# First-stage routing queries in three products, and TensorE takes the last v row

## The edit

In stage 0 the queries are made in three products, of heads 0-1 (256 columns), 2-5 (512) and 6-7 (256); each is followed by its own transposes and scores. The 256-column weights come in one load of 1 MB each instead of two halves. The third product's scores go to the bank of the first, and TensorE waits for head 1's indices before it writes them. The heads are still routed in groups of 1, 1, 2, 2 and 2. Stages 1 to 3 stay at two products.

In the last stage TensorE's v rows are picks 3, 7, ..., 127 instead of 1, 5, ..., 125, 32 either way, and VectorE's last row is 126. The sum of TensorE's part into the residual, and the mean square, are done in two halves of 512 columns, the first as soon as TensorE's first half is ready, and the two mean squares are then added. The final product and the store of both tiles are in halves too.

```diff
@@ -66,6 +66,9 @@
 PQT0 = PQR0 + 1
 USES = PQR0 + 4
 
+FIRST_QUERIES = ((0, 2), (2, 6), (6, 8))
+EXTRA_USES = 2
+
 
 
 
@@ -74,7 +77,8 @@
            ("bk", (BKR,), BANK), ("bv", (BV,), BANK)]
           + [(("gate", g), (GATES[g],), BANK) for g in range(GATE_CHUNKS)]
           + [(name, (BR0 + 2 * i, BR0 + 2 * i + 1), BANK) for i, name in enumerate(("wa", "wb", "wc"))]
-          + [(("wo", i), (WO0 + i,), BANK) for i in range(2)] + [(("pq", i), (PQR0 + 2 * i,), BANK) for i in range(2)])
+          + [(("wo", i), (WO0 + i,), BANK) for i in range(2)]
+          + [(("pq of", i), (PQR0 + 2 * i,), (h1 - h0) * P) for i, (h0, h1) in enumerate(FIRST_QUERIES)])
 DOUBLE = ([("c", (PC,), C_WIDTH), ("aqk", (AQR, AKR), 384), ("av", (AV,), 384), ("bqk", (BQR, BKR), BANK),
            ("bv", (BV,), BANK), (("gate", 0), (G0,), BANK), (("gate", 1), (G1,), BANK),
            (("gates", 2), (G2, G3), BANK), (("gates", 4), (G4, G5), BANK)]
@@ -87,6 +91,8 @@
 
 
 def parts_of(name):
+    if WIDTH_OF[name] == 2 * P:
+        return 1
     return 2 if name in BRANCHES else 2 * len(USES_OF[name])
 
 
@@ -138,7 +144,7 @@
 GATE_PARTS = (1, 2, 3, 4, 5, 6, 7, 8)
 
 PE_LIST = tuple(range(48, PICKS, 2))
-PE_LAST = tuple(range(1, PICKS, 4))
+PE_LAST = tuple(range(3, PICKS, 4))
 
 IN_ROUTE = (2, 3, 3)
 DIAGS = 8
...
@@ -283,7 +290,7 @@
             return acc if s == 0 and g % 2 else sc
 
         def route_banks(s, buf):
-            if buf == 0:
+            if buf != 1:
                 return sc[:, 0:BANK], sc[:, BANK:2 * BANK]
             return (psT, psO) if s == 0 else proj
 
...
@@ -334,15 +341,28 @@
         gelu_ready = mark("gelu_ready", 1)
         coef_ready = mark("coef_ready", 1)
         fin_mean, fin_root, fin_row = sem("fin_mean"), sem("fin_root"), sem("fin_row")
+
+        pe_half_sum = sem("pe_half_sum")
         out_written = sem("out_written")
         dve_done = sem("dve_done")
 
+        def use_at(s, use):
+            return s * USES + (EXTRA_USES if s > 0 else 0) + use
+
         def bank_of(s, use):
-            return (s * USES + use) % 2
+            return use_at(s, use) % 2
 
         def freed(s, use):
 
-            return (s * USES + use) // 2 + 1
+            return use_at(s, use) // 2 + 1
+
+        def queries(s):
+
+
+            return FIRST_QUERIES if s == 0 else ((0, 4), (4, 8))
+
+        def queries_with(s, head):
+            return [h0 <= head < h1 for h0, h1 in queries(s)].index(True)
 
         def w_slot(s, name, part, kc, width):
 
...
@@ -501,9 +522,11 @@
             sp.wait_ge(h2_copied.sem, h2_copied.at(STAGES - 1))
             sp.dma_start(gffn[:, :], bcast(g_final)).then_inc(gfinal_in, 16)
             for t in range(TILES):
-                sp.wait_ge(fin_row, t + 1)
-                sp.dma_start(out[t], final_dst(t)).then_inc(out_written, 16)
-            sp.wait_ge(out_written, 16 * TILES)
+                for half in range(2):
+                    cols = slice(half * BANK, (half + 1) * BANK)
+                    sp.wait_ge(fin_row, 2 * t + half + 1)
+                    sp.dma_start(out[t][:, cols], final_dst(t)[:, cols]).then_inc(out_written, 16)
+            sp.wait_ge(out_written, 16 * 2 * TILES)
 
 
         @block.gpsimd
@@ -691,9 +714,9 @@
                 if s == 0:
                     root(1, 0, 1)
                 act.wait_ge(rms_ready.sem, rms_ready.at(s, 1))
-                for i in range(2):
-                    evac(s, PQR0 + 2 * i, rowtmp[:, i, :], scale=rms[:, 1:2])
-                    evac(s, PQT0 + 2 * i, pqT[:, 4 * i:4 * i + 4, :])
+                for i, (h0, h1) in enumerate(queries(s)):
+                    evac(s, PQR0 + 2 * i, rowtmp[:, i % 2, 0:(h1 - h0) * P], scale=rms[:, 1:2])
+                    evac(s, PQT0 + 2 * i, pqT[:, h0:h1, :])
                 if s > 0:
 
                     act.wait_ge(route_ready.sem, route_ready.at(s, 1))
@@ -746,7 +769,7 @@
                 dve.wait_ge(rows_used, n)
                 x = xs[:, s % TILES, :]
                 before = x if k == 0 else acc[:, :]
-                after = x if k == PICKS - 1 else acc[:, :]
+                after = x if k == dve_picks(s, 1)[-1] else acc[:, :]
                 V.scalar_tensor_tensor(out=after, in0=rows[:, slot, :], scalar=coef[:, k:k + 1],
                                        in1=before, op0=ALU.mult, op1=ALU.add).then_inc(rows_used, 1)
 
@@ -1054,12 +1077,12 @@
 
             def route(s, first, n, steps, counts):
 
-                buf = first // (HEADS // 2)
+                buf = queries_with(s, first)
                 picks = slice(first * TOPK, (first + n) * TOPK)
                 dve.wait_ge(route_ready.sem, route_ready.at(s, buf))
                 for hh in range(n):
                     lists = [(first + hh) * 2 + p for p in range(2)]
-                    at = (first + hh) % (HEADS // 2) * KEYS
+                    at = (first + hh - queries(s)[buf][0]) * KEYS
                     raws = [route_banks(s, buf)[p][:, at:at + KEYS] for p in range(2)]
                     for j, raw in zip(lists, raws):
                         noted(V.max(tops[:, j, 0:8], raw))
@@ -1141,14 +1164,32 @@
 
                 mean_square(stat[:, 0:1], xs[:, t, :], final_dst(t), D).then_inc(fin_mean, 1)
 
+            def last_sums():
+
+                t = TILES - 1
+                dve.wait_ge(rows_used, dve_rows(STAGES, 0))
+                for half in range(2):
+                    if half == 0:
+                        dve.wait_ge(pe_half_sum, 1)
+                    else:
+                        dve.wait_ge(pe_rows_used, pe_rows(STAGES))
+                    xh = xs[:, t, half * BANK:(half + 1) * BANK]
+                    V.tensor_tensor(xh, vsum[half][:, :], xh, ALU.add).then_inc(pe_sum_used, 1)
+                    dve.wait_ge(pe_sum_used, 2 * (STAGES - 1) + half + 1)
+                    noted(mean_square(stat[:, 2 + half:3 + half], xh, final_dst(t)[:, half * BANK:(half + 1) * BANK], D))
+                settle()
+                V.tensor_tensor(stat[:, 0:1], stat[:, 2:3], stat[:, 3:4], ALU.add).then_inc(fin_mean, 1)
+
             def final_rows(t):
 
                 if t == 0:
                     dve.wait_ge(gfinal_in, 16)
                 dve.wait_ge(fin_root, t + 1)
                 link(V.reciprocal(stat[:, 8:9], stat[:, 4:5]))
-                V.scalar_tensor_tensor(out=final_dst(t), in0=xs[:, t, :], scalar=stat[:, 8:9], in1=gffn[:, :],
-                                       op0=ALU.mult, op1=ALU.mult).then_inc(fin_row, 1)
+                for half in range(2):
+                    cols = slice(half * BANK, (half + 1) * BANK)
+                    V.scalar_tensor_tensor(out=final_dst(t)[:, cols], in0=xs[:, t, cols], scalar=stat[:, 8:9],
+                                           in1=gffn[:, cols], op0=ALU.mult, op1=ALU.mult).then_inc(fin_row, 1)
 
 
             V.memset(headrow[:, :], 0.0).then_inc(headrow_zero, 1)
@@ -1173,8 +1214,7 @@
             adds.part(44)
             final_rows(0)
             adds.rest()
-            adds.sums()
-            final_mean(1)
+            last_sums()
             final_rows(1)
 
 
@@ -1398,16 +1438,18 @@
                     transposes(s, H2T0 + i, [xs[:, s % TILES, c * P:(c + 1) * P] for c in range(4 * i, 4 * i + 4)])
                 for i in range(2):
                     evacuated(s, H2T0 + i)
-                for buf in range(2):
-                    row_chunk(s, ("pq", buf))
-                    turned(s, PQR0 + 2 * buf, PQT0 + 2 * buf, buf, 4)
+                for buf, (h0, h1) in enumerate(queries(s)):
+                    row_chunk(s, ("pq of" if s == 0 else "pq", buf))
+                    turned(s, PQR0 + 2 * buf, PQT0 + 2 * buf, buf % 2, h1 - h0)
                     evacuated(s, PQT0 + 2 * buf)
-                    for hh in range(4):
-                        h = 4 * buf + hh
+                    if buf == 2:
+
+                        pe.wait_ge(index_ready.sem, index_ready.at(s, FIRST_QUERIES[0][1] - 1))
+                    for h in range(h0, h1):
                         for p in range(2):
                             half = slice(p * HD, (p + 1) * HD)
                             bank = route_banks(s, buf)[p]
-                            last = nc.tensor.matmul(bank[:, hh * KEYS:(hh + 1) * KEYS], pqT[half, h, :],
+                            last = nc.tensor.matmul(bank[:, (h - h0) * KEYS:(h - h0 + 1) * KEYS], pqT[half, h, :],
                                                     keys[half, h, :], start=True, stop=True)
                     last.then_inc(route_ready.sem, 1)
 
@@ -1422,6 +1464,8 @@
                         last = nc.tensor.matmul(vsum[half][:, :], diags[:, j % DIAGS, :],
                                                 rows[:, slot, half * BANK:(half + 1) * BANK],
                                                 start=(j == 0), stop=(j == len(pe_picks(s)) - 1))
+                        if s == STAGES - 1 and j == len(pe_picks(s)) - 1 and half == 0:
+                            last.then_inc(pe_half_sum, 1)
```

(19 more changed lines are left out.)

## What the kernel has to compute

```python
def peer_ffn(h, w_q, sub_keys, u, v_e):
    q = (h @ w_q).reshape(bsz, seq, PEER_HEADS, 2, PEER_KEY_DIM // 2)
    scores = jnp.einsum('bshpd,hpkd->bshpk', q, sub_keys).astype(jnp.float32)
    top_s, top_i = lax.top_k(scores, PEER_TOPK)
    cand = top_s[..., 0, :, None] + top_s[..., 1, None, :]
    best_s, best_c = lax.top_k(cand.reshape(bsz, seq, PEER_HEADS, PEER_TOPK * PEER_TOPK), PEER_TOPK)
    ...
    idx = i1 * PEER_KEYS + i2
    gate = jax.nn.softmax(best_s, axis=-1).astype(h.dtype)
    ...
        act = jax.nn.gelu(jnp.einsum('tkd,td->tk', u[ic], xc), approximate=False)
        return jnp.einsum('tk,tkd->td', gc * act, v_e[ic])

def reference(...):
    for l in range(DEPTH):
        ...
        h2 = rmsnorm(x, g_ffn[l])
        x = x + peer_ffn(h2, w_peer_q[l], peer_sub_keys[l], peer_u[l], peer_v[l])
    return rmsnorm(x, g_final)
```

## The kernel as it stood

| | before |
|---|---|
| time, median of 3 runs | 1824.36 us (1823.73 to 1824.94) |
| the profiled execution's own time | 1822.29 us |
| its span | 1820.5 us |
| TensorE, VectorE, ScalarE, GpSimd busy | 1112.1, 1457.7, 241.7, 980.1 us |
| bytes moved | 703.07 MB, mean 386 GB/s |
| chain that ended last, by engine | DMA 43%, VectorE 34%, TensorE 11%, no wait seen 5%, GpSimd 4% |

### One profiled run, no edit

One profiled execution on the slowest core, in us unless ns is written; L12 is line 12 of the kernel. 1 busy time (PEld: TensorE's weight loads), 2 busy tenths in 40 slices (PEclk: granted clock), 3 DMA queues, 4 the chain that ended last, 5 costly groups with the idle time before them and its releaser, 6 DMA issues.

```text
span 1820.5 us, 11088 instructions
## 1 busy us (share of the span) xinstructions
PE 1112.1 (61%) x2767; PEld 496.0 (27%) x2767; DVE 1457.7 (80%) x2817; ACT 241.7 (13%) x541; POOL 980.1 (54%) x1028
## 2 busy tenths in 40 slices
PE   8988773656767676672777767665577730004554
PEld 4444421332322232231332233333332210001111
DVE  1134999998779983888978996589889999997777
ACT  1230111121011001112011100211201100001010
POOL 0000536665447662555546675355556777777773
PEclk9989887877889898865889988977779975557788
DMA  9946999999999999999999999999999999999997
GB/s 326 333 173 235 367 401 400 409 405 407 403 406 410 395 390 402 409 406 408 406 404 409 387 380 404 405 409 404 408 404 409 409 376 410 409 410 409 410 410 289
DMA packets 220307, 703.07 MB, mean 386 GB/s; under 512 B 19682, under 2 KB 32818, under 8 KB 220244
## 3 DMA queue, kind: packets, MB, share of 16 engines
q0 software_dynamic: 147456, 536.94, 74.6%
q1 hardware_dynamic: 72787, 165.43, 24.5%
HBM read 700.97 MB, written 1.32 MB: 386 GB/s over the span
## 4 chain that ended last, share of the span: by engine, by line
DMA 43%; DVE 34%; PE 11%; issue 5%; POOL 4%; SPq 2%; ACT 1%; DVEq 0%; POOLq 0%; ACTq 0%
DMA rows<-peer_v,index 18%; DMA rows<-peer_u,index 14%; DVE acc L750 12%; DMA weights<-w_in 10%; DVE rows L740 9%; PE proj L1225 8%; POOL rows L527 4%; PE proj L1212 1%; SPq L447 1%; DVE gates L1123 1%; DVE gates L1124 1%; DVE gates L1121 1%; DMA rows<-w_in 1%; DVE topi L1068 1%; DVE topi L1075 1%
## 5 line engine op out<-in xcount | busy, mean ns | idle before, releaser
L527 POOL DMA_INDIRECT rows<-peer_u,index x512 | 489.6, 956 | 517.7 <-DVE rows L740 247.5
L740 DVE SCALAR_TENSOR_TENSOR rows<-rows,acc 128x1024 f32<-128x1024 f32 x512 | 603.9, 1217 | 59.1 <-DMA rows<-peer_u,index 54.8
L527 POOL DMA_INDIRECT rows<-peer_v,index x512 | 490.2, 957 | 296.0 <-DVE acc L750 162.8
L750 DVE SCALAR_TENSOR_TENSOR acc<-rows,coef,acc 128x1024 f32<-128x1024 f32 x352 | 452.9, 1287 | 98.8 <-DMA rows<-peer_v,index 76.0
L1225 PE MATMUL proj<-weights,hT 128*128 128x512 f32 (+2 forms) x944 | 478.6, 663 | 86.8 <-DMA weights<-w_in 72.9
L1422 PE MATMUL psT<-rows,attention 128*128 128x512 f32 x304 | 188.2, 704 | 325.4 <-ACT attention L549 169.2
L1225 PEld LDWEIGHTS proj<-weights,hT 128*128 128x128 f32 x944 | 202.6, 223 | 334.8 <-issue 210.8
L1422 PEld LDWEIGHTS psT<-rows,attention 128*128 128x128 f32 x304 | 48.3, 199 | 462.5 <-DMA rows<-peer_v,index 291.2
L1422 PE MATMUL psO<-rows,attention 128*128 128x512 f32 x304 | 173.9, 657 | 0.0
L549 ACT ACTIVATE attention<-ident,coef 128x128 f32<-128x128 f32 x152 | 58.0, 399 | 334.6 <-PE psO L1422 330.4
L1355 PE MATMUL psT<-ident,attention 128*128 128x128 f32 x96 | 23.4, 350 | 123.5 <-DVE recip L976 52.3
(11 more groups left out here) (171 smaller groups left out, 842.4 us busy)
## 6 DMA issues: line engine op xcount, KB each, us to landing
weights<-w_in SPq DMA_DIRECT2D x60, 1024.0 KB, 17.3
weights<-w_out SPq DMA_DIRECT2D x16, 1024.0 KB, 15.7
weights<-w_pq SPq DMA_DIRECT2D x16, 1024.0 KB, 20.1
weights<-w_in SPq DMA_DIRECT2D x20, 768.0 KB, 15.5
rows<-w_in SPq DMA_DIRECT2D x12, 1024.0 KB, 15.5
rows<-peer_u,index POOLq DMA_INDIRECT x512, 16.1
rows<-peer_v,index POOLq DMA_INDIRECT x512, 17.0
weights<-w_a SPq DMA_DIRECT2D x8, 768.0 KB, 10.6
```

The costliest lines, as they stand in the source:

```text
L527: pool.indirect_dma_start(rows[:, slot, :], None, (peer_u, peer_v)[phase], bass.IndirectOffsetOnAxis(ap=index[:, s % 2, k:k + 1], axis=0))\
L740: V.scalar_tensor_tensor(out=rows[:, slot, :], in0=rows[:, slot, :], scalar=1.0, in1=acc[:, :], op0=ALU.mult, op1=ALU.mult, accum_out=acts ...
L750: V.scalar_tensor_tensor(out=after, in0=rows[:, slot, :], scalar=coef[:, k:k + 1], in1=before, op0=ALU.mult, op1=ALU.add).then_inc(rows_us ...
```

## Forecast, written ahead of the run

The prediction took the start of the row gathers as the first stage's pace, with full transfers afterwards. From 1824.4 us it took about 1.5 us for early gathers, nothing for the end: 1822.9 us, range 1818.5 to 1827.5 us.

## Measured

About level: a run takes 0.43% more time than it did.

The change made the kernel slower: 1831.17 us (median of 6 runs, 1829.32 to 1833.99) against 1824.45 us (6 runs, 1822.30 to 1826.01). The ratio is 1.0043, 95% interval 1.0033 to 1.0053. The ratio is estimated from all runs and isn't the quotient of the two medians, which is 1.0037 and lies in the interval. The profiled execution took 1833.99 us, with a span of 1832.3 us. It is the slowest of the six (three took 1829.3 to 1829.6 us, three 1832.8 to 1834.0 us), so what is read from it is more than the 6.7 us between the medians.

A forecast was written before the change was run, and what follows sets the result against it.

The forecast's parts named there:

- The route of head 0 and the gathers start 4.7 us earlier: Stage 0: a two-head first product starts the route near 170.8 us and the first gather near 180.7 us, 4.7 us earlier.
- the score matmuls were taken as 4 instead of 16: Stage 0, ahead of head 0's route: 4 instead of 16 score matmuls, with shorter copies, help start it 4.7 us earlier.
- TensorE reaches stage 1 about 5 us later: Third group's scores wait for head 1's indices, near 190.2 us; stage 1's first projection ends near 199.6, not 194.5 us.
- the sum: Whole forecast: 1824.4 us less about 1.5 us gives 1822.9 us.
- Of the early gathers 1 to 2 us survive: GpSimd stalls 4 us before the thirteenth gather, at 199.6 instead of 200.46 us; 1 to 2 of 4.7 us remain.
- its way to slower: VectorE, almost never idle, waits 5 us for stage 1's projections, tail loses 1 us: 1829 us; chance of slower 0.12.
- The end is worth nothing on average: Last stage: moving VectorE's last add to TensorE and halving the end gives between 1 us lost and 1 us won.
- The 0.4 us that the halved store was to give back: End of the last stage: storing in halves gives back some 0.4 us.

## Looking back

### Why the prediction was wrong

Main cause: stage 1's first projection ended 10 us later after the start of the first query product (39.5 against 29.5 us), and VectorE, which needs a root taken behind stage 1's A and B projections before it may route stage 0's last two heads, stood 14.28 us where it had stood 1.00 us. From its reciprocal to the end, 1564.2 and 1564.8 us passed, so all but 0.6 us of it reached the end. These places are from the slowest of six executions, in which 9.3 us more lay between the first product and that reciprocal; the medians differ by 6.7 us. That such a delay is paid by itself was shown in the kernel before: with only eleven matmuls that nobody reads put ahead of stage 1, that projection ended 4.8 us later and the time was 4.5 us longer, while the gather that waits for the projection (the thirteenth) came no later.

Point by point:

- *The route of head 0 and the gathers start 4.7 us earlier.* Right in kind, 4.0 us in size: the first gather came 16.5 us after the first product's start, where it was 20.4 us. The product gave 3.4 us of it. The rest was estimated too high: the score matmuls were taken as 4 instead of 16, but the 16 are trace records of eight matmuls, and four matmuls have 8; and ScalarE's copy began 0.6 us behind the product's end instead of at once, since ScalarE had a root to take first.
- *TensorE reaches stage 1 about 5 us later, and its first projection ends near 199.6 instead of 194.5 us.* The mechanism was right and the size half of what came, also after setting aside that the whole stretch began 3.05 us late in that execution. The 10.0 us are 4.64 us of standing for head 1's indices, 1.9 us of the third round of copies, transposes and scores, 3.0 us for the projection at a lower granted clock (8.82 against 5.83 us) and 0.45 us at the transposes and copies ahead of it. The clock was no term of the sum at all; from 185 to 200 us the mean granted clock was 0.70 (1.00 before), that is partly the level of 1.2 and partly that of 2.4 GHz.
- *Of the early gathers 1 to 2 us survive, because bytes moved earlier shift the end.* This is the step that failed: nothing survived. The working ahead of it left 0.9 us, not 1 to 2 (a thirteenth gather at 199.6 instead of 200.46 us), and that gather came 4.3 us later instead, counted from the first product. But it isn't what set the time. The high transfer rate was read as the pace, but VectorE's place behind stage 1's projections set it, and its stand of 1.00 us before the change shows that no slack was there. VectorE came 4.0 us earlier and waited that much longer; transfers then ran at 329 GB/s from 270 to 300 us, where they had 394. The prediction had this as its way to slower, with 5 us of delay, 1 us lost at the end and 1829 us (its own terms add up to 1830.4 us), and gave slower a chance of 0.12. It is what happened, with a longer delay and without the loss at the end.
- *The end is worth nothing on average.* Right: with the end of the change alone the kernel took 1823.49 us against 1822.98 us, ratio 1.0001 (0.9991 to 1.0011). The 0.4 us that the halved store was to give back were stated without a working; from the start of the final product to the end of the span the two traces have 4.3 us before and 4.0 us with the change.
- The range to 1827.5 us missed 1831.17 us by 3.7 us.

What of the change makes the projection late is less sharp. With the third scores moved behind the projection, so that TensorE waits nowhere, the time was still 0.32% above before (0.43% with the change), with overlapping intervals; by the medians it was 7.1 us (6.7 us with the change). So the wait is worth some 2 us at most in the changed kernel, and it isn't shown that it is worth anything there, though by itself, added to the kernel before with its two products, it made the projection 11.9 us later and cost 11.6 us. With the gaps in the query rounds filled as well, the granted clock stayed at 1.00 from 160 to 200 us, and 0.15% or 3.1 us stayed. So 3 to 4 us go to the lower clock in rounds that the split makes shorter and more broken. In the trace of the filled kernel the reciprocal came 3.7 us later than before, counted from the first product: 1.2 us of it is the later end of the projection, 0.65 us the scores that were moved behind it, and 1.7 us are B matmuls at the lower clock. What the third round costs by itself is thus not separated. Each of these parts is uncertain by about 2 us, since the kernels were measured at different times and the clock differs from run to run (in the trace with only the end changed the projection, too, took 7.52 us).

The wait can't simply be dropped: VectorE is still reading heads 0 and 1 from the two banks that the third group's scores go to. The Trainium skill, "PSUM — Partial Sum Buffer", section "PSUM bank collisions raise a hardware error", has it that two engines may not touch one bank in the same partitions at a time, even at different columns. No run here shows such a collision; the waits in the code keep to it. With a bank of its own for the first and for the third group, ordered by a semaphore, nothing waits for indices, but the kernel still took 1828.44 us, ratio 1.0029 (1.0017 to 1.0040): the first scores then took 2.35 instead of 0.71 us, the second product 9.46 and the projection 7.29 us.

### What to carry to other kernels

A transfer rate near its ceiling doesn't prove that the end follows the bytes: look for the place where the busiest engine waits for another chain, and take its stand there as the slack. Here it was 1 us, so starting the gathers 4 us earlier bought nothing, and nearly every microsecond by which TensorE's next stage came later was paid (4.5 of 4.8 us, and 11.6 of 11.9 us). When a product is split to get a first piece out early, sum what the engine behind it pays for the whole list: the extra round, the wait for reused banks, and matmuls at the lower clock where the round is more broken.

### What the runs showed of the hardware

- The granted TensorE clock fell in places that weren't foreseen, and not in every execution. The same 16 matmuls of the first projection took 8.82 us in the changed kernel, behind a stand of 4.64 us; but they took 5.82 us in the kernel with the wait alone, behind a stand of over 10 us, where the transposes in between ran slow (1.94 against 1.09 us), and 7.52 us in the one with only the end changed, where TensorE stood no longer than 1.87 us at a time from the first query product on. Filling gaps of 0.5 to 1.2 us in the query rounds with matmuls that nobody reads went with a granted clock of 1.00 from 160 to 200 us, where it had been 0.91.
- Weight loads that move beside the gathers take long. The chain of waits of the changed kernel has two loads of 1 MB, with 20.29 and 20.99 us:

```profile
198.70 19.14 PE proj L1265 x48
217.87 20.29 DMA weights<-w_in
238.20 3.71 PE proj L1265 x8
241.93 20.99 DMA weights<-w_in
262.96 3.71 PE proj L1265 x8
```

  The second of the two took 21.00 us before, too. The loads begin when TensorE frees a slot, so a late projection makes them late by as much. The Trainium skill, "DMA: Bandwidth & Descriptors", section "Queues, rings and completion order", says that a transfer engine serves its queues in turn, packet by packet. That fits loads and gathers moving side by side, at 408 GB/s from 217 to 240 us and 403 GB/s from 241 to 263 us; no run here measured the share of each.
